# First block's down projection with tokens as the stationary operand

**Profile.** The page is one execution under the profiler, slowest core; times in us unless marked ns, Lnnn a source line. Parts: engine busy times, 40 slices in busy tenths (PEclk is TensorE's granted clock), DMA queues, the critical chain, the costliest instruction groups (busy, mean ns, idle before and its releaser), DMA issues.

```text
span 1858.3 us, 28004 instructions
## 1 busy us (share of the span) xinstructions
PE 1828.3 (98%) x9891; PEld 1520.4 (82%) x9891; DVE 1424.2 (77%) x2555; ACT 1022.7 (55%) x1899; POOL 75.0 (4%) x110
## 2 busy tenths in 40 slices
PE   8999999999999999999999999999999999999998
PEld 7888878788899978667888888998857888888886
DVE  5887777876686776876678788986778568877978
ACT  5777664544466654555644345764466554333666
POOL 1111100000000000100200000000010020000000
PEclk9999999999999999999999999999999999999999
DMA  4222245399765513521246766653541135675664
GB/s 145 80 76 73 80 136 194 117 319 302 246 209 178 188 57 97 110 66 35 87 145 211 227 220 213 205 170 85 120 84 47 57 103 186 195 239 195 226 198 136
DMA packets 229464, 281.32 MB, mean 151 GB/s; under 512 B 55250, under 2 KB 130016, under 8 KB 229344
## 3 DMA queue, kind: packets, MB, share of 16 engines
q1 hardware_dynamic: 229240, 279.76, 48.1%
q10 hardware_dynamic: 104, 0.03, 0.0%
HBM read 228.98 MB, written 41.94 MB: 146 GB/s over the span
## 4 chain that ended last, share of the span: by engine, by line
PE 90%; DVE 5%; ACT 2%; issue 1%; DMA 1%; SPq 1%; DVEq 0%; ACTq 0%
PE bank_b L3034 15%; PE bank_b L3036 15%; PE bank_b L3035 15%; PE bank_a L3034 12%; PE bank_a L3036 11%; PE bank_a L3035 11%; PE bank_b L3524 2%; PE bank_b L3628 2%; PE bank_a L3609 1%; DVE w_lo L1902 1%; DVE arena L1902 1%; PE bank_a L3059 1%; PE bank_a L3062 1%; PE bank_a L3065 1%; DVE arena L1905 1%
## 5 line engine op out<-in xcount | busy, mean ns | idle before, releaser
L1902 DVE TENSOR_TENSOR w_lo<-w_raw,w_hi 128x512 fp32r<-128x512 f32 (+1 forms) x599 | 392.4, 672 | 198.8 <-ACT w_hi L1580 126.2
L3034 PE MATMUL bank_b<-h_hi,w_hi 128*128 128x512 f32 (+1 forms) x952 | 372.8, 392 | 0.4 <-DVE w_lo L1902 0.4
L3036 PE MATMUL bank_b<-h_hi,w_lo 128*128 128x512 f32 (+1 forms) x952 | 369.2, 388 | 0.0
L3035 PE MATMUL bank_b<-h_lo,w_hi 128*128 128x512 f32 (+1 forms) x952 | 369.1, 388 | 0.0
L1580 ACT ACTIVATE w_hi<-w_raw 128x512 fp32r<-128x512 f32 (+3 forms) x308 | 176.1, 589 | 240.1 <-PE bank_b L3036 90.4
L3034 PEld LDWEIGHTS bank_b<-h_hi,w_hi 128*128 128x128 f32 x952 | 178.8, 188 | 40.1 <-DVE w_lo L1902 2.9
L3035 PEld LDWEIGHTS bank_b<-h_lo,w_hi 128*128 128x128 f32 x952 | 178.8, 188 | 36.8 <-issue 1.4
L3036 PEld LDWEIGHTS bank_b<-h_hi,w_lo 128*128 128x128 f32 x952 | 178.7, 188 | 36.8
L3034 PE MATMUL bank_a<-h_hi,w_hi 128*128 128x512 f32 x513 | 201.0, 392 | 0.3
L3036 PE MATMUL bank_a<-h_hi,w_lo 128*128 128x512 f32 x513 | 199.6, 389 | 0.0
L3035 PE MATMUL bank_a<-h_lo,w_hi 128*128 128x512 f32 x513 | 199.6, 389 | 0.0
(11 more groups left out here) (452 smaller groups left out, 3684.4 us busy)
## 6 DMA issues: line engine op xcount, KB each, us to landing
w_raw<-in_w_up_dram SPq DMA_DIRECT2D x240, 256.0 KB, 3.9
split_f<-in_w_down_dram SPq DMA_DIRECT2D x110, 256.0 KB, 4.5
factor_sums<-split_f SPq DMA_DIRECT2D x104, 256.0 KB, 4.1
w_raw<-factor_sums SPq DMA_DIRECT2D x79, 256.0 KB, 3.4
w_raw<-in_w_down_dram SPq DMA_DIRECT2D x51, 256.0 KB, 2.9
ssum<-in_w_down_dram SPq DMA_DIRECT2D x34, 256.0 KB, 2.9
arena<-arena SPq DMA_DIRECT2D x32, 268.0 KB, 4.3
w_raw<-in_w_in_dram SPq DMA_DIRECT2D x64, 128.0 KB, 2.3
```

The source lines that it names most:

```text
L1902: return nc.vector.tensor_tensor(out_, a, b, op)
L3034: nc.tensor.matmul(out_, a_hi, b_hi, start=start, stop=False, skip_group_check=loose)
L3035: nc.tensor.matmul(out_, a_hi, b_lo, start=False, stop=False, skip_group_check=loose)
L3036: return nc.tensor.matmul(out_, a_lo, b_hi, start=False, stop=stop, skip_group_check=loose)
```

**Starting point.**

- median of 3 runs: 1862.02 us
- the profiled execution: its time, its span: 1860.07 us, 1858.3 us
- TensorE matmul (PE): 1828.3 us busy, 98% of the span
- TensorE weight load (PEld): 1520.4 us, 82%
- VectorE (DVE): 1424.2 us, 77%
- ScalarE (ACT): 1022.7 us, 55%
- GpSimd (POOL): 75.0 us, 4%
- chain that ended last: PE 90%, DVE 5%, ACT 2%, DMA 1%
- granted TensorE clock, mean: 0.998 of full speed
- DMA: 281.32 MB, mean 151 GB/s

**Computes.**

```python
# first block, feed-forward part: D_MODEL = 1024, D_FF = 4096, SEQ = 512
h2 = rmsnorm(x, g_pre_mlp)
a = jnp.square(jax.nn.relu(jnp.einsum('bsd,df->bsf', h2, w_up)))
ff = jnp.einsum('bsf,fd->bsd', a, w_down)        # the down projection
x = x + rmsnorm(ff, g_post_mlp)                  # its norm, and the residual
# second block, layer 0, begins with
h = _rmsnorm(x, g_mix[l])
p = h @ w_in[l].astype(h.dtype)
```

**Patch.**

`down_features(FIRST, ...)` becomes `first_tokens`: the activations of 128 tokens are the stationary operand and 512 columns of a weight factor move. The result then has tokens on the partitions (`y_tok`); the sum of squares is a row sum taken by ScalarE's `accum_out`, and the rstd is one number per partition, worked out for the two token tiles of the back half together and for tokens 0 and 1 apart. Each row is scaled by its rstd, transposed back by TensorE in blocks of 128x128, and added to `x_t` in halves of 256 tokens with the gain as a scalar per partition. The last products are ordered `w22`, `w21` for token tile 0, then for token tile 1; eight of the 30 unread matmuls stay. The first chunk of the next projection waits for two banks to be read. Renumbered counters, the removed helpers and blank lines are left out:

```diff
+X_ORDER = [("back", f) for f in range(6)] + [("front", f) for f in range(4)] + [
+    ("back", 6), ("back", 7)] + [("front", f) for f in range(4, KT)]
+X_AT = {op: KT + n + 1 for n, op in enumerate(X_ORDER)}
...
-SUMS1 = [(op, t) for op in ("u2", "u3", "c22", "v", "z") for t in range(2)]
+SUMS1 = [(op, t) for op in ("u2", "u3", "c22", "v") for t in range(2)] + [
+    ("z", 0), ("sv", 0), ("sv", 1), ("z", 1), ("sc", 0), ("sc", 1), ("sz", 0), ("sz", 1)]
...
+        y_tok = arena[:, 0:8, :]
+        y_junk = arena[:, 20:28, :]
...
+            def y_square(src, half, token):
+                nc.scalar.activation(y_junk[:, 2 * token + half, :], src, ACT.Square,
+                                     accum_out=tok[:, half, token:token + 1]).then_inc(tok_sq, 1)
+            def y_square_of(name, t, half, token):
+                act.wait_ge(end_summed, SUM1_AT[(name, t)])
+                y_square(y_tok[:, 2 * token + half, :], half, token)
+            def x_out(number, token):
+                act.wait_ge(tok_step, 5 * number + 5)
+                nc.scalar.activation(y_tok[:, 2 * token, :], acc_x[:, token, :], ACT.Copy,
+                                     scale=tok[:, 6, token:token + 1]).then_inc(bank_copied, 1)
+            split_layer(0, 0)
+            split_layer(0, 1)
+            act.wait_ge(as_ready, 2 * (DPS[FIRST] + 14))
             for t in range(2):
-                if t == 0:
-                    act.wait_ge(yt_made, 1)
-                else:
-                    act.wait_ge(w_used, N_END1 - 2)
-                nc.scalar.activation(mixg[:, 2 * t:2 * t + 2, FRONT], in_tiles(acc_x[:, t, :]), ACT.Copy).then_inc(bank_copied, 1)
-            for f in range(KT):
-                if f < 4:
-                    act.wait_ge(bank_copied, 6 + f // 2 + 1)
-                act.wait_ge(end_summed, SUM1_AT[("v" if f < 4 else "z", f % 4 // 2)])
-                square(mixg[:, f, :], f, 2 * KT, 2 * (KT - 1))
-            for n in range(3):
-                split_layer(0, n)
-            post_guess(3)
+                y_square_of("c22", t, 1, 2 + t)
+            split_layer(0, 2)
+            for t in range(2):
+                y_square_of("v", t, 0, 2 + t)
             split_layer(0, 3)
+            tokens_guess(0, slice(2, 4))
+            y_square_of("z", 0, 1, 0)
+            act.wait_ge(yt_made, 3)
+            y_square(acc_x[:, 0, :], 0, 0)
+            y_square_of("z", 1, 1, 1)
+            tokens_guess(1, slice(0, 1))
+            act.wait_ge(w_used, N_END1)
+            y_square(acc_x[:, 1, :], 0, 1)
+            tokens_guess(2, slice(1, 2))
+            x_out(1, 0)
+            x_out(2, 1)
...
-                        act.wait_ge(x_new1, KT + f + 1)
+                        act.wait_ge(x_new1, max(X_AT[("back", f)], X_AT[("front", f)]))
...
+            def token_sum(token, half, acc):
+                tt(y_tok[:, 2 * token + half, :], acc[:, token % 2, :], sums_of[FIRST][3][:, token % 2, :], ALU.add).then_inc(end_summed, 1)
+            def scale_token(name, t, half, token):
+                dve.wait_ge(end_summed, SUM1_AT[(name, t)])
+                nc.vector.tensor_scalar(y_tok[:, 2 * token + half, :], y_tok[:, 2 * token + half, :], tok[:, 6, token:token + 1],
+                                        None, ALU.mult).then_inc(end_summed, 1)
+            def x_add_turned(part, f):
+                if part == "back":
+                    bank = (acc_v if f < 4 else acc_z)[:, f // 2 % 2, :]
+                    dve.wait_ge(xt_made, KT + f // 2 + 1)
+                else:
+                    bank = (acc_v if f < 4 else acc_y)[:, f // 2 % 2, :]
+                    dve.wait_ge(xt_made, KT + 4 + f // 2 + 1)
+                c = BACK if part == "back" else FRONT
+                stt(x_t[:, f, c], bank[:, f % 2 * HS:f % 2 * HS + HS], cols1[:, C_QMLP + f:C_QMLP + f + 1], x_t[:, f, c],
+                    ALU.mult, ALU.add).then_inc(x_new1, 1)
+            x_adds = iter(X_ORDER)
+            def x_next(count):
+                for _ in range(count):
+                    x_add_turned(*next(x_adds))
+            split_lo(N_END1)
+            split_lo(N_END1 + 1)
+            dve.wait_ge(yt_made, 1)
+            token_sum(2, 0, acc_v)
             dve.wait_ge(w_used, N_DOWN + DOWN_AT[FIRST][("t4", DPS[FIRST] - 1)] + 1)
-            down_sum("v", 0, mixg[:, 0:2, BACK], acc_v)
-            down_sum("v", 1, mixg[:, 2:4, BACK], acc_v)
+            token_sum(3, 0, acc_v)
+            split_lo(N_END1 + 2)
+            dve.wait_ge(tok_sq, TT + 4)
+            tokens_var(0, slice(2, 4))
             dve.wait_ge(yt_made, 2)
-            down_sum("z", 0, mixg[:, 4:6, FRONT], acc_z)
-            add_square(1, 2 * KT, 2 * (KT - 1), 2)
-            dve.wait_ge(w_used, N_END1)
-            down_sum("z", 1, mixg[:, 6:8, FRONT], acc_z)
-            for f in range(2, KT - 1):
-                add_square(f, 2 * KT, 2 * (KT - 1), 2)
-            def first_splits():
-                for n in range(3):
-                    split_lo(N_END1 + n)
-            rstd_of(3, acc_y[:, 0, :], 1, D, first_splits)
-            dve.wait_ge(rstd_ready, 3)
-            dve.wait_ge(end_summed, len(SUMS1))
-            dve.wait_ge(bank_copied, COPIES_BEFORE[0])
+            token_sum(0, 1, acc_z)
+            tokens_rstd(0, slice(2, 4))
+            scale_token("v", 0, 0, 2)
+            scale_token("v", 1, 0, 3)
+            dve.wait_ge(w_used, N_DOWN + DOWN_AT[FIRST][("w22", DPS[FIRST] - 1)] + 1)
+            token_sum(1, 1, acc_z)
+            dve.wait_ge(tok_sq, TT + 6)
+            tokens_var(1, slice(0, 1))
+            scale_token("c22", 0, 1, 2)
+            scale_token("c22", 1, 1, 3)
+            tokens_rstd(1, slice(0, 1))
+            scale_token("z", 0, 1, 0)
+            split_lo(N_END1 + 3)
+            x_next(2)
+            dve.wait_ge(tok_sq, TT + 8)
+            tokens_var(2, slice(1, 2))
+            x_next(2)
+            tokens_rstd(2, slice(1, 2))
+            scale_token("z", 1, 1, 1)
             dve.wait_ge(cols_out, 1 + 3 * DEPTH2)
-            def input_split(e):
-                if e == 1:
-                    split_lo(N_END1 + 3)
-                elif e >= 4:
-                    split_lo(N_END1 + e)
+            x_next(6)
 
             first = before(0)
-            x_update(1, 1, cols_all[:, 0, L_MIX:L_MIX + KT], C_QMLP,
-                     (first["sq_ready"], first["sq_added"], first["stat_ready"]), input_split,
-                     lambda: split_lo(first_chunk(0) + M_A + KT))
+            for f in range(KT):
+                dve.wait_ge(xg_round, KT + f + 1)
+                stt(h_lo[:, f, :], x_t[:, f, :], cols_all[:, 0, L_MIX + f:L_MIX + f + 1], h_hi[:, f, :].bitcast(F32),
+                    ALU.mult, ALU.subtract).then_inc(xg_ready, 1)
+                x_next((2, 1, 1, 1, 1, 0, 0, 0)[f])
+                if 2 <= f < 4:
+                    add_square(f - 1, first["sq_ready"], first["sq_added"], first["stat_ready"], True)
+                if f >= 4:
+                    split_lo(N_END1 + f)
+            split_lo(first_chunk(0) + M_A + KT)
+            for t in range(3, KT):
+                add_square(t, first["sq_ready"], first["sq_added"], first["stat_ready"], True)
...
-                for out_, c in tiles:
+                for j, (out_, c) in enumerate(tiles):
+                    if freed is not None and j in freed:
+                        pe.wait_ge(x_new1, freed[j])
...
-            down_features(FIRST, relu_out, 4 * (F1G - 1))
-            pe.wait_ge(end_summed, SUM1_AT[("u2", 1)])
-            pe.wait_ge(sq_ready, 3 * KT)
-            nc.tensor.matmul(acc_y[:, 0, :], ones[:, :], sq[:, 3, :], start=True, stop=False)
-            pe.wait_ge(sq_added, 2 * (KT - 1) + KT - 2)
-            nc.tensor.matmul(acc_y[:, 0, :], ones[:, :], ssum[:, :], start=False, stop=True).then_inc(stat_ready, 1)
-            for _ in range(30):
+                        product(1, kind, DP - 2, accs[kind], (t,), False, False)
+                        product(1, kind, DP - 1, accs[kind], (t,), False, True).then_inc(yt_made, 1)
+            def first_tokens(emptied):
+                dp = DPS[FIRST]
+                pe.wait_ge(relu_out, emptied)
+                for n, (kind, q) in enumerate(DOWN_ORDER[FIRST][0:4 * dp]):
+                    if n == 4:
+                        pe.wait_ge(relu_out, emptied + 4)
+                    product(FIRST, kind, q, accs[kind], range(2), q == 0, False).then_inc(w_used, 1)
+                for kind, q in DOWN_ORDER[FIRST][4 * dp:-5]:
+                    if q == 0:
+                        pe.wait_ge(bank_copied, {"w21": 2, "t4": 4, "w22": 6}[kind])
+                    product(FIRST, kind, q, accs[kind], range(2), False, False).then_inc(w_used, 1)
+                product(FIRST, "t4", dp - 1, acc_v, (0,), False, False).then_inc(yt_made, 1)
+                product(FIRST, "t4", dp - 1, acc_v, (1,), False, False).then_inc(w_used, 1)
+                for kind in ("w22", "w21"):
```

(115 more changed lines are left out.)

**Estimate beforehand.** TensorE was taken to bound the kernel (98% of the span). From 1862.0 us, less 6.4 for the down projection, less 4.6 for the junction, plus 1.0 for slow restart: 1852.0 us, range 1847.5 to 1857.

**Effect.** Faster: a run takes 0.93% less time than it did.

The kernel after took 1845.35 us (median of 5 runs, 1842.80 to 1846.63), against 1862.02 us before (median of 5, 1859.27 to 1862.47): 16.7 us less, a ratio of 0.9907 with a 95% interval of 0.9896 to 0.9918. The forecast was 1852.0 us, 1847.5 to 1857: the direction was right, the gain larger than the range allowed.

The account below looks back on a forecast made before the run.

Parts of the forecast that it names:

- fewer, wider matmuls make the dense stage shorter: Down projection: 112 products at 1.371 us each instead of 1.429 us, giving back 6.4 us.
- the other form's price, 0.2286 us: Down projection: each 512-column matmul with tokens stationary costs 228.6 ns, from 175 filling 40 us in the last layer.
- charge of 1 us for a slow restart: Junction: TensorE restarts slowly after idling with only eight filler matmuls, adding 1 us in the next projection's first chunk.
- the junction would shrink: Last product to next projection: TensorE's wait falls from 14.1 us to 9.5 us, 4.6 us less.
- The forecast's 14.1 us before: Junction before the change: TensorE waits 681.50 − 667.39 = 14.1 us from last product to next projection.
- the length of VectorE's queue from the last product to the last rstd: Junction: the second rstd stands in DVE's queue until about 6.4 us after the last product.
- The 3.1 us from that rstd to the projection: Junction, after the second rstd: scaled copy, transposes, add and rounding add 3.1 us.
- The way to the other side: Projection's first chunks at lower clock, transposes queued behind DVE: junction 9 us worse, pace gains nothing, 1864 us; slower 0.02.

**Why the prediction was right in direction and too small.**

The main cause of the outcome is the wider moving operand in the down projection, and next to it the shorter junction between the last product and the next projection. With the products cut back to 256 columns and everything else of the change in place, the kernel took 1855.0 us, 9.65 us more than the 1845.35 us with 512 columns, and its down projection took 161.3 us as before the change, against 154.0 us (152.45 us where the clock stayed up) with 512. The remaining 7.7 us, to the 1862.73 us of the kernel before in the same later runs, are the junction's, of which the traces show 6.6 us. Two things stay open. The cut doubles matmuls and weight loads alike, and with 256 columns the loads too were busy all of a 40 us window (33.10 us with 512); that the step exceeds columns ÷ 2.4 GHz by the same 13 ns at both widths speaks for a fixed cost of the pair and against a limit of the loads at 256 columns alone, but no run separates the two. And no run tells how much of the junction's gain comes from the rstd per token and how much from the new order of the last products.

- That fewer, wider matmuls make the dense stage shorter was right; the term was mis-sized, at 6.4 us. The steps are 0.120 us for 256 columns (1343 steps from 505.89 to 667.11 us before) and 0.2267 us for 512 (661 steps from 508.40 to 658.24 us after). So a product of 12 or 6 matmuls costs 1.440 and 1.360 us, and 112 products give 8.96 us. With the clock up at its start the stage took 152.45 us against 161.3, a gain of 8.9 us. Two steps of the forecast failed. It divided 40 us by the matmuls that a window of 40 us counts; such a count takes in those that reach over its edges (336, where 40 ÷ 0.120 = 333 start), which made 0.120 into 0.119. And it took the other form's price, 0.2286 us, from the last layer, whose matmuls start 0.231 us apart (172 steps from 1760.12 to 1799.85 us before); here they start 0.2267 us apart. On a difference of 0.080 us per product such errors weigh heavily.
- The forecast's charge of 1 us for a slow restart fell in another place. What it was read from is real: in the kernel before, after 3 us without a matmul and a short burst, the granted clock was 0.60 and 0.55 in the two stretches from 672 to 676 us, during the unread matmuls. After the change, at the junction the clock stayed at 1.00 and the first chunk took 2.88 us against 2.74 before. But at the start of the down projection, after 2.20 us without a matmul, nine matmuls ran 0.43 us apart and cost 154.0 − 152.3 = 1.7 us in the profiled execution (152.3 = 672 × 0.2267). That stretch stands in the kernel before as well; there the clock did not fall in its trace.
- That the junction would shrink was right, and mis-sized too: 4.6 us forecast, 14.3 − 7.5 = 6.8 us measured to the start of the projection, 6.6 us with its first chunk. (The forecast's 14.1 us before was taken from a modelled end; by the step between matmuls it is 14.3 us.) The step that failed is the length of VectorE's queue from the last product to the last rstd, 6.4 us by the forecast and 4.6 us in the trace. The forecast put two sums, scalings and eight half-width adds on this path, at 0.69 us for a full-width pass and 0.45 us for a half one. It does not spell its sum out; two sums, two scalings and eight adds at these prices make 6.4 us. In the trace the last sum began at 657.30 us, before the last product ended at 658.47 us, and four half-width adds, not eight, stand ahead of the last rstd, as the new code orders them; the other adds follow it. So 1.4 us of sums and 1.8 us of adds were counted that do not lie in this stretch; against them stand a weight split (0.60 us) and the small passes of the rstds (1.4 us in all), which the forecast did not list. The prices were somewhat high too: two half-width adds take 0.79 us from start to start (661.74 to 662.53 us), two scalings by a number per partition took 0.88 us together, and a pass with two tensors takes 0.60 us (660.10 to 660.70 us), its end overlapping the next. The 3.1 us from that rstd to the projection were sized rightly: 2.9 us measured. That this queue is what binds was shown by three more passes in it, which moved the scaled copy that follows the rstd by 1.8 us and the projection by 2.7 us (one run).
- A further source seemed to be in the trace: before, the first rounded tile was ready 2.0 us before the run of 30 unread matmuls let the projection begin. With 8 of them in the kernel before, the wait fell by 1.3 us, but the first chunk ran at half clock and took 1.5 us longer, and the time did not change (0.9993, 0.9983 to 1.0002). After the change eight are enough in the trace: TensorE stands for 1.60 us there, not for 3.08, and the clock stays at 1.00. That the shorter norm and the transposes are what keeps it up is an inference; no run varied them alone.
- The way to the other side, a projection that starts at the lower clock behind queued transposes, did not come about. A piece of it did when the three extra passes let TensorE stand for 3.41 us: its transposes took 1.97 us instead of 1.09.

7.3 us in the stage and 6.6 us at the junction make 13.9 us. The medians differ by 16.7 us, with an interval from 15.3 to 19.4 us (0.9896 and 0.9918 of 1862.02 us). Where the 1.4 to 5.5 us above the sum come from is not shown. In the two profiled executions, 14.8 us apart in span, 1.45 us arose ahead of the changed stage, and the stage began between 504.29 and 505.89 us in six traces. That scatter is there from the first 14 us on, which the change leaves alone: the first matmul of 512 columns of the whole kernel starts at 13.80 us in the trace before and at 11.81 us in the one after, and over the six traces (11.75 to 13.80 us) the later this start, the later the stage. A clock that did not fall in other executions would add up to 1.7 us. How often it falls was not measured.

The Trainium skill bears on two of these points. Its page "TensorE: Matmul & The Clock Gate", section "Wait — 56ns, not 53.3ns?", says that back-to-back matmuls start columns ÷ 1.2 GHz apart at the low clock and columns ÷ 2.4 GHz plus about 2.5 ns at the high one. At the low clock the traces agree: 0.427 us for 512 columns (six steps from 505.23 to 507.79 us after the change) and 0.213 us for 256 (ten steps from 507.06 to 509.19 us in the kernel before with eight unread matmuls). At the high clock the addition here is 0.2267 − 512/2400 = 0.0133 us, and as much for 256 columns (0.120 − 0.1067); an estimate by that page's 2.5 ns gives 1.7 us for the 672 matmuls that are gone. By the measured 13.3 ns they give 8.96 us, and the measurement decides. Its page "VectorE: DVE Perf Modes", section "Mode 2×_2P — use both read ports for one tensor", says that an f32 tensor_scalar in SBUF runs at twice the rate of an f32 tensor_tensor; here, at 512 elements, one such pass took 0.49 us and the other kind 0.69; from start to start it is 0.39 (0.88 − 0.49) and 0.60 us. The direction agrees, and the whole pass gains 1.4 to 1.5 times.

**What to carry to other kernels.**

Where TensorE is dense, count the matmuls, not only the columns: each, with its weight load, costs 13 ns here beyond its columns at the full clock, so the operand that gives the widest moving side should move, if the layout of the result can be mended cheaply (here by 32 transposes in a junction that became 6.6 us shorter all the same). At a junction, follow the one queue that ends last, count in the new code which passes stand in it ahead of the step that releases the next stage, and price each kind of pass from its own rows. Read steps from start to start in the stage itself; a count per window and a price from another layer were each off by about 1%, and that hid 2.5 of the 9 us.

**What the runs showed of the hardware.**

- The same 2.20 us without a matmul ahead of the down projection was followed by half clock in three of the five traces that have it (the kernel after, the kernel before with eight unread matmuls, and the one with three extra passes; granted 0.58, 0.82 and 0.57 from 504 to 508 us), and by full clock in two. The page "TensorE: Matmul & The Clock Gate" of the Trainium skill, section "What's actually happening", says of a kernel's start that the number of slow matmuls differs between runs of the same kernel. In the middle of a kernel the traces agree in that the fall differs from execution to execution.
- The fixed part of a matmul with its weight load, 13.3 ns, shows at the high clock only, with 256 columns (0.120 us) and with 512 (0.2267 us) alike: at the low one the step is 512/1.2 GHz = 0.427 us with nothing added. Whether it belongs to the matmul or to the load, no run tells.
- The last layer's matmuls of the same form start 0.231 us apart on average, at a granted clock of 1.00, and not 0.2267. In the trace before, the step differs with the tile that holds the weight factor: 12 steps on `sq_r` took 2.81 us (1761.70 to 1764.51 us), 24 on `w_hi` and `w_lo` a little later 2.76 and 2.72 us per 12 (1767.31 to 1772.79 us). No run told why; it stays open.
